# Attention units on TensorE: a fixed order of steps, or two orders in turn

**Profiler page.** How to read it: one execution, slowest core, us unless ns; L and a number is a source line. 1 busy time by engine, 2 the same in 40 slices (tenths; PEclk the granted TensorE clock), 3 DMA queues, 4 the chain that set the end, 5 groups by cost and what they waited for, 6 DMA issues and landing times.

```text
span 1235.9 us, 19101 instructions
## 1 busy us (share of the span) xinstructions
PE 1212.3 (98%) x7591; PEld 1011.4 (82%) x7591; DVE 641.2 (52%) x1215; ACT 585.3 (47%) x1139; POOL 333.3 (27%) x165
## 2 busy tenths in 40 slices
PE   7999999999999999999999999999999999999998
PEld 6799879998887666666999887878878888888898
DVE  4587654876666577987471333333333670103444
ACT  5534245616422477888563445454544312443334
POOL 2434331110133100000203422233331644434441
PEclk9999999999999999999999999999999999999999
DMA  8325414577475120100123222222121332233321
GB/s 249 110 81 189 139 35 143 165 209 189 78 136 119 35 65 6 36 1 1 36 69 103 71 67 68 68 69 69 51 65 57 102 102 82 88 120 103 102 69 69
DMA packets 131264, 111.74 MB, mean 90 GB/s; under 512 B 38834, under 2 KB 128048, under 8 KB 131184
## 3 DMA queue, kind: packets, MB, share of 16 engines
q1 hardware_dynamic: 129696, 106.92, 29.7%
q10 hardware_dynamic: 1488, 3.71, 1.3%
HBM read 104.85 MB, written 2.10 MB: 87 GB/s over the span
## 4 chain that ended last, share of the span: by engine, by line
PE 70%; DVE 4%; ACT 2%; issue 0%; ACTq 0%; DVEq 0%
PE banks L1314 34%; PE banks L1303 8%; PE banks L1337 5%; PE banks L1879 3%; PE banks L1725 3%; PE banks L1742 3%; PE banks L1757 3%; PE banks L1780 2%; PE banks L1836 2%; PE banks L1893 1%; PE banks L1404 1%; DVE w_lo L1979 1%; PE banks L1924 1%; PE banks L1279 1%; ACT prob L1119 1%; DVE prob L2333 1%
## 5 line engine op out<-in xcount | busy, mean ns | idle before, releaser
L635 POOL TENSOR_TENSOR w_lo<-raw,w_hi 128x1024 fp32r<-128x1024 f32 x130 | 319.8, 2481 | 802.4 <-ACT w_hi L719 802.3
L1314 PE MATMUL banks<-act_hi,w_hi 128*128 128x512 f32 x704 | 277.8, 395 | 0.1
L1314 PE MATMUL banks<-act_hi,w_lo 128*128 128x512 f32 x704 | 275.0, 391 | 0.0
L1314 PE MATMUL banks<-act_lo,w_hi 128*128 128x512 f32 x704 | 275.0, 391 | 0.0
L719 ACT ACTIVATE w_hi<-raw 128x1024 fp32r<-128x1024 f32 (+1 forms) x162 | 161.1, 1043 | 123.5 <-PE banks L1314 94.1
L1314 PEld LDWEIGHTS banks<-act_hi,w_hi 128*128 128x128 f32 x704 | 132.7, 188 | 28.6 <-issue 1.3
L1314 PEld LDWEIGHTS banks<-act_lo,w_hi 128*128 128x128 f32 x704 | 132.6, 188 | 28.1
L1314 PEld LDWEIGHTS banks<-act_hi,w_lo 128*128 128x128 f32 x704 | 132.6, 188 | 26.7
L1303 PE MATMUL banks<-w_hi,act_hi 128*128 128x256 f32 x384 | 109.1, 284 | 1.1 <-DVE w_lo L1979 1.1
L1303 PE MATMUL banks<-w_hi,act_lo 128*128 128x256 f32 x384 | 108.6, 283 | 0.0
L1303 PE MATMUL banks<-w_lo,act_hi 128*128 128x256 f32 x384 | 108.6, 283 | 0.0
(11 more groups left out here) (400 smaller groups left out, 2356.5 us busy)
## 6 DMA issues: line engine op xcount, KB each, us to landing
raw<-w_in SPq DMA_DIRECT2D x32, 1024.0 KB, 5.7
raw<-gla_w_in SPq DMA_DIRECT2D x11, 1024.0 KB, 5.3
raw<-nsa_w_in SPq DMA_DIRECT2D x29, 256.0 KB, 4.1
raw<-nsa_w_in SPq DMA_DIRECT2D x6, 1024.0 KB, 6.5
raw<-gla_w_out SPq DMA_DIRECT2D x4, 1024.0 KB, 6.4
ada_first<-w_ada SPq DMA_DIRECT2D x4, 1024.0 KB, 8.0
raw<-nsa_w_out SPq DMA_DIRECT2D x16, 256.0 KB, 4.4
raw<-w_branch_a SPq DMA_DIRECT2D x4, 1024.0 KB, 5.1
```

Source lines behind the costliest of these rows:

```text
L635: pool.tensor_tensor(w_lo[:, u, k], raw[:, u, k], w_hi[:, u, k].bitcast(F32), ALU.subtract).then_inc(lo_done, 1)
L1314: mm = pe.matmul(b[:], w[:, u, k, m * P:(m + 1) * P], x[:, k, :], start=(k == 0 and n == 0), stop=(k == KT - 1 and n == 2))
```

**Old kernel.**

- time, median of 3 runs: 1237.16 us (1236.05 to 1237.3)
- the profiled execution: time, span: 1237.63 us, 1235.9 us
- mean granted TensorE clock: 0.998
- PE busy: 1212.3 us (98%)
- DVE busy: 641.2 us (52%)
- ACT busy: 585.3 us (47%)
- POOL busy: 333.3 us (27%)
- attention units: first score, last matmul of the values: 415.4 us, 587.0 us

**Task.**

```python
s = jnp.where(smask, jnp.einsum('bghtd,bgtksd->bghtks', qb, k_sel), NEG)
ps = jax.nn.softmax(s.reshape(B, G, HPG, Q_BLOCK, n_top * SEL_BLOCK), axis=-1).reshape(s.shape)
o_s = jnp.einsum('bghtks,bgtksd->bghtd', ps, v_sel)
...
s = jnp.where(wmask, jnp.einsum('bghtd,bgsd->bghts', qb, kwin), NEG)
o_w = jnp.einsum('bghts,bgsd->bghtd', jax.nn.softmax(s, axis=-1), vwin)
...
o = jnp.einsum('bshc,bshcd->bshd', gates, out).reshape(B, S, NSA_Q) * jax.nn.silu(z)
```

**Patch.** In even steps the scores stay first, then come the turnings, the gate piece and the values. In odd steps the values come first, then the turnings, the gate piece and the scores. So the values of two units and the scores of two units stand side by side, and the gate piece moves behind the turnings. VectorE's and ScalarE's programs, the buffers and the waits are as before.

```diff
             c_values(3)
             scores(1)
             for u in range(NUNIT + 2):
-                if u + 2 < NUNIT:
-                    scores(u + 2)
-                z_steps(u)
+                forward = u % 2 == 0
+                if forward:
+                    if u + 2 < NUNIT:
+                        scores(u + 2)
+                elif u >= 2:
+                    values(u - 2)
                 if 1 <= u <= NUNIT:
                     if u == 1:
                         pe.wait_ge(c_read, 4)
                     turn_weights(u - 1)
-                if u >= 2:
+                z_steps(u)
+                if not forward:
+                    if u + 2 < NUNIT:
+                        scores(u + 2)
+                elif u >= 2:
                     values(u - 2)
             pe.wait_ge(gain_ready, 1)
```

**Estimate beforehand.** The prediction took TensorE to set the pace in the attention units and to bound what follows. Gate pieces -4.5 us, ScalarE's hold-up +1 and the ring +1.5 made -2 us: 1235.0 us, range 1230.5 to 1239.5.

**Outcome.** Run time went up by 1.6%.

The changed kernel took 1257.07 us (median; 1254.7 to 1258.02) against 1237.16 us: a ratio of 1.016, 95% interval 1.0146 to 1.0174. It is 1.6% slower. The profiled execution's span is 1255.5 us against 1235.9 us.

The account below looks back on a forecast made before the run.

Parts of the forecast that it names:

- Saving on changes of tile shape: TensorE in the attention units: four changes of shape instead of six per two units, 2 x 0.17 = 0.34 us less.
- The ring: In the 18 pairs outside the first 28 units: about 4.97 against 4.92 us at 384 keys, about 1.5 us lost altogether.
- a saved change of shape: Values of the odd unit at 384 keys, directly behind those of the even one: 0.80 - 0.17 = 0.63 us.
- the ring through VectorE alone: At 384 keys: values 0.63, turning 0.80, scores 0.92, VectorE's maximum to end of copy 2.54, together 4.89 us.
- ScalarE in the ring as the slow case: ScalarE's latency joins, 18 pairs lose 0.4 us each, gate pieces give only 2 us: about 1242 us; slower 0.18.
- Gate pieces: First 28 units, TensorE the limit: 14 pairs x 0.34 us give about 4.5 us, less 1 us for ScalarE's gate-piece copy.
- That what the units gain or lose reaches the end: After the attention units: what follows is bound by TensorE, so the sum of -2 us reaches the kernel's end.

**Why the prediction was wrong.**

The prediction said 1235.0 us, 1230.5 to 1239.5. The change took 1257.07 us, 1.6% more than the 1237.16 us before.

**The main cause.** Putting values and turnings ahead of the scores in odd steps joined three engines in one ring, a chain in which each step waits for the one before it and the last releases the first again: values, turning, scores on TensorE, maximum on VectorE, exponentials, scaling and copy on ScalarE, and the values of the next odd unit, which wait for that copy. With 384 keys its parts add up to 5.89 us per two units, where TensorE had needed 4.92 us. In the units of 512 keys the values of odd units start 7.23 us apart (565.13 and 572.36 us), against 6.21 us before. Eight pairs of each lose about 8 x (0.97 + 1.02) = 16 us; their stretches measured 15.1 us more. With ScalarE's copy moved ahead of the exponentials, and TensorE's order left as changed, the kernel took 1239.43 us: 17.6 of 19.9 us came back.

**Point by point.**

- *Saving on changes of tile shape, put at 0.34 us per two units.* Where TensorE runs without a wait the size was right: in the steadiest units of 256 keys with gate pieces, two units took 5.45 us with the gate piece moved alone, and 5.11 us with the changed order once ScalarE's copy came first, 0.34 us less (starts of the values, first with the gate piece alone, then with the copy first):

```profile
465.65 0.66 PE L1757 MATMUL banks<-probT,v_tok 128*64 128x128 f32 x8
...
471.10 0.66 PE L1757 MATMUL banks<-probT,v_tok 128*64 128x128 f32 x8
```

```profile
470.45 1.09 PE L1757 MATMUL banks<-probT,v_tok 128*64 128x128 f32 x16
...
475.56 1.09 PE L1757 MATMUL banks<-probT,v_tok 128*64 128x128 f32 x16
```

  It did not add up: all units of 128 and 256 keys together took 74.1 us in both of these kernels, so what some pairs gained others lost. A shorter program for TensorE was worth something only where the others waited for TensorE.
- *The ring.* The prediction saw that one would close in the units without gate pieces and sized it at 4.97 us per two units of 384 keys against 4.92 us, a loss of 1.5 us in all. This is the step that failed: the ring measured 5.89 us. The prediction led it through VectorE alone, maximum to the end of its copy, 2.54 us. Both heads' copies are needed, and ScalarE's stands behind the exponentials of the next unit and a scaling: from the start of the maximum to the values it took 1.08 + 1.22 + 0.50 + 0.52 = 3.32 us, 0.78 us more. Another 0.17 us was taken off the values for a saved change of shape, but a turning follows them in the ring, and they took 0.80 us and not 0.63 us. Even the ring through VectorE alone was too short: with ScalarE's copy moved ahead it measured 5.28 us.
- *ScalarE in the ring as the slow case, 0.4 us for each pair and 1242 us.* The right mechanism was named, as the way to a slower time (chance 0.18) and at less than half its size: it cost 0.97 to 1.02 us for each of 16 pairs.
- *How little slack there was.* In the old order a ring was closed as well, over the bank of the turned weights. In the timeline of the kernel before, 520 to 528 us, it reads:

```profile
521.26 0.88 PE L1742 MATMUL banks<-ident,prob 128*128 128x128 f32 x6
...
522.18 0.55 DVE L2354 COPY probT<-banks 128x384 f32<-128x384 f32 x1
...
522.65 0.55 DVE L2333 CUSTOM_DVE_ANT_0 prob<-banks,key_mask 128x384 f32<-128x384 f32 x1
...
523.72 0.61 ACT L1119 ACTIVATE prob<-prob,wstat 128x384 f32<-128x384 f32 x1 [0.27 <-DVE wstat L2333]
...
525.43 0.47 ACT L1132 ACTIVATE probT<-banks 128x384 f32<-128x384 f32 x1
...
526.17 0.88 PE L1742 MATMUL banks<-ident,prob 128*128 128x128 f32 x6
```

  From a turning (521.26 us) it goes by VectorE's copy (522.18) and maximum (522.65) to the exponentials (523.72) and ScalarE's copy (525.43). With 0.52 us from the copy's start to what it releases, as after the change, that ends at 525.95 us, and the second turning behind the first starts at 526.17 us. So the ring took 4.69 of 4.91 us; 0.22 us were free. The old order kept scores and values beside it. The new one puts them into it: 0.80 + 0.81 + 0.96 = 2.57 us from values to maximum, where turning and VectorE's copy had taken 0.92 + 0.47 = 1.39 us. 4.69 + 2.57 - 1.39 = 5.87 us, and 5.89 us was measured. But for the 0.52 us, which was read after the change, the trace of before has close to all of these numbers, so the prediction could have had this sum.
- *Gate pieces, put at a gain of 4.5 us (14 x 0.34 us is 4.8 us) less 1 us.* These units lost 3.4 us instead. The values waited for ScalarE's copy here too (3.3 us in 4 waits, none before), and TensorE's granted clock went to half for some 3.4 us, which cost at most 1.7 us. With the gate piece moved alone the kernel took 1234.95 us, 0.998 of the time before (0.997 to 0.999). So that part of the change was good. The new order spoilt it, and with ScalarE's copy first it added nothing to it.
- *That what the units gain or lose reaches the end* held: the units lost 18.8 us and the span 19.6 us; the other 0.8 us lay ahead of the first score, before anything that the change touches.

In the wait that the profile names, the instruction that waits was no guide to the cure; what it waits for was. The profile said that the values waited for ScalarE's copy. With the values put back behind the turnings the kernel still took 1256.69 us, and the turnings waited 1.15 us for the same copy. With scores moved ahead of the turnings it took 1262.17 us; as its trace reads, VectorE's program has the copy of a turning ahead of the next maximum, so the maximum came no sooner. That each engine takes its program in order is what makes these rings. The Trainium skill, "PSUM — Partial Sum Buffer", section "Engine vs sequencer instructions", says that ScalarE's and VectorE's queues are strict first-in, first-out and that matmuls start and end in program order. The trace of that run agrees: VectorE stood 1.53 us before a copy, the last 0.84 us of it with the scores for its next maximum done.

What stays open: with ScalarE's copy first, a ring over VectorE's copy remains (5.28 us per two units of 384 keys against 4.92 us before). An order of all three engines that keeps the saving there was not tried, nor was ScalarE's copy first in the kernel before.

**What to carry to other kernels.**

When a pipelined loop is reordered on one engine, follow each engine's program in order around the loop, through every buffer that is waited for, and add the ring up; compare it with the time that an iteration takes now. Here a ring with 0.22 us to spare in 4.9 us turned an expected saving of 0.3 us into a loss of 1 us when scores and values entered it. And when a wait appears, ask what the releasing engine did just before, not only how to delay the one that waits.

**What was not expected of the hardware.**

TensorE's granted clock fell to 0.50 after two short waits of 0.31 and 1.12 us between 434 and 436.3 us, a stretch in which TensorE was busy 0.88 of 2.30 us, VectorE 1.96 and ScalarE 1.88 us; 512-column matmuls then ran 0.63 us instead of 0.39 us. The Trainium skill, "TensorE: Matmul & The Clock Gate", section "Part 1: The HAM clock gate", says that throttled is the default state and that activity releases it; the dip agrees with that. But such waits did not always bring it. With the values put back behind the turnings, TensorE waited 0.31 and 1.20 us in the same place and was busy 0.79 of the same 2.30 us, and the granted clock stayed at 1.00. Later waits of 1.05 us, one in each 5.9 us, left it at 1.00 too in the windows from 440 to 620 us. So the dip is no fixed part of what the change costs, and what sets it off is not shown here.
